# Sampled attention: where the first sequence is loaded, who issues the loads, and where the key copies stand

## The diff under test

The 1 MB of sequence 0, and the branch gates of all sequences (8 small loads), are loaded by SyncE in the attention stage, in its tiles 5 and 6, into buffers made ahead of that stage. The buffers are now of 1, 3 and 4 sequences. In the sample stage SyncE issues the loads of sequences 1 to 7 in order, and ScalarE issues none. ScalarE copies the keys of sequences 4 and 5 ahead of the first exponentials; VectorE copies those of sequence 4 ahead of the first maxima and those of sequence 5 between the maxima and the rest of the softmax. TensorE's order stays as it was.

```diff
--- before.py
+++ after.py
@@ -1185,11 +1185,12 @@
 
         def load_sequence(sp, l, b, kv, done):
 
+
             for n in range(NPAGE):
                 page = sp.value_load(pages[0:1, NPAGE * b + n:NPAGE * b + n + 1], min_val=0, max_val=NPOOL - 1)
                 src = a["cache_nsa_kv"][l][bass.ds(page, 1)].rearrange("o (p t) k g d -> (o p) t (k g d)", t=4)
-                sp.dma_start(kv[32 * n:32 * n + 32, b % 4, 0, :, :], src[:, :, 2 * P:4 * P]).then_inc(done, 16)
-            sp.dma_start(kv[:, b % 4, 1, :, :], a["state_win_kv"][l, b].rearrange("(p t) k g d -> p t (k g d)", t=4)).then_inc(done, 16)
+                sp.dma_start(kv[32 * n:32 * n + 32, 0, :, :], src[:, :, 2 * P:4 * P]).then_inc(done, 16)
+            sp.dma_start(kv[:, 1, :, :], a["state_win_kv"][l, b].rearrange("(p t) k g d -> p t (k g d)", t=4)).then_inc(done, 16)
 
         def keep_window(sp, l, b, done):
 
@@ -1202,14 +1203,15 @@
 
             return [wt.columns(DC, a["w_in"][l][:, C_HG + i * P:C_HG + (i + 1) * P]) for i in range(NHG)]
 
-        def attention_stage(l, pj, kvn, gn, kct, vcn, oa, ob, nhi, nlo, follow):
+        def attention_stage(l, pj, kvn, gn, kct, vcn, oa, ob, nhi, nlo, ahead, gs, follow):
+
 
             NU = HEADS * 4
             names = ("ev_done", "win_out", "tz0", "tz1", "s_done", "max_done", "neg_done", "exp_done", "w_done",
-                                     "p_done", "t_done", "pt_act", "pt_dve", "pv_done", "o_done", "first_cmp")
+                                     "p_done", "t_done", "pt_act", "pt_dve", "pv_done", "o_done", "first_cmp", "ahead_in")
             with stage(nc, *names) as sems, ExitStack() as st:
                 (ev_done, win_out, tz0, tz1, s_done, max_done, neg_done, exp_done, w_done, p_done, t_done, pt_act, pt_dve,
-                 pv_done, o_done, first_cmp) = sems
+                 pv_done, o_done, first_cmp, ahead_in) = sems
                 tz_in = [tz0, tz1]
                 tz = sb("tz", [P, 2, GROUPS, SEQ], at=st)
                 sc = sb("sc", [P, 4, 2 * SEQ + 64], at=st)
@@ -1264,7 +1266,15 @@
                         load_tile(i)
                         if i in (4, 8):
                             load_bias(i // 4 + 1)
+                        if i == 5:
+                            load_sequence(sp, l, 0, ahead[:, 0, :, :, :], ahead_in)
+                        if i == 6:
+                            for n in range(NB):
+                                sp.dma_start(gs[32 * (n % 4):32 * (n % 4) + 32, n // 4, :],
+                                             gate_dram[n].rearrange("(r h) i -> (h i) r", r=3),
+                                             allow_slow_non_contiguous=True).then_inc(ahead_in, 16)
                     sp.wait_ge(win_out, 16 * NB)
+                    sp.wait_ge(ahead_in, 80 + 16 * NB)
 
                 @block.tensor
                 def _(pe):
@@ -1443,18 +1453,18 @@
 
                 wt.base += NT
 
-        def sample_stage(l, pj, kvn, kct, vcn, oa, kv):
-
-            with stage(nc, "in0", "in1", "in2", "in3", "in4", "in5", "in6", "in7", "gs_in", "qbd_done", "kt_done", "ka_done", "kb_done",
+        def sample_stage(l, pj, kvn, kct, vcn, oa, kv, gs):
+
+            with stage(nc, "in1", "in2", "in3", "in4", "in5", "in6", "in7", "qbd_done", "kt_done", "ka_done", "kb_done",
                        "s_done", "sa_done", "mx_done", "neg_done", "exp_done", "w_done", "p_done", "t_done", "ta_done",
                        "tb_done", "pv_done", "sq_done", "ob_done", "ot_done") as (
-                    in0, in1, in2, in3, in4, in5, in6, in7, gs_in, qbd_done, kt_done, ka_done, kb_done, s_done, sa_done, mx_done,
+                    in1, in2, in3, in4, in5, in6, in7, qbd_done, kt_done, ka_done, kb_done, s_done, sa_done, mx_done,
                     neg_done, exp_done, w_done, p_done, t_done, ta_done, tb_done, pv_done, sq_done, ob_done,
                     ot_done), ExitStack() as st:
-                rows_in = [in0, in1, in2, in3, in4, in5, in6, in7]
+                rows_in = {1: in1, 2: in2, 3: in3, 4: in4, 5: in5, 6: in6, 7: in7}
+                seq = [kv[n][:, j, :, :, :] for n, size in enumerate((1, 3, 4)) for j in range(size)]
                 kT = sb("kT", [P, 2, 2, PAST], at=st)
                 qbd = sb("qbd", [P, NB, GROUPS, R, NI], at=st)
-                gs = sb("gs", [P, 2, 3], at=st)
                 sc = [pj[:, Q0 + 2:Q0 + 4, :], pj[:, Q0:Q0 + 2, :]]
                 scc = sb("scc", [P, 2, 32], at=st)
                 pT = sb("pT", [P, 2, 5, P], at=st)
@@ -1474,24 +1484,19 @@
 
                 @block.sync
                 def _(sp):
-                    for b in range(0, NB, 2):
-                        load_sequence(sp, l, b, kv[b // 4], rows_in[b])
-                        if b == 4:
-                            for n in range(NB):
-                                sp.dma_start(gs[32 * (n % 4):32 * (n % 4) + 32, n // 4, :],
-                                             gate_dram[n].rearrange("(r h) i -> (h i) r", r=3),
-                                             allow_slow_non_contiguous=True).then_inc(gs_in, 16)
-                    for b in range(0, NB, 2):
+                    for b in range(1, NB):
+                        load_sequence(sp, l, b, seq[b], rows_in[b])
+                    for b in range(1, NB):
                         sp.wait_ge(rows_in[b], 80)
 
                 @block.tensor
                 def _(pe):
                     def turn_keys(b):
-                        half, j = divmod(b, 4)
-                        pe.wait_ge(rows_in[b], 80)
+                        if b in rows_in:
+                            pe.wait_ge(rows_in[b], 80)
                         for br in range(2):
                             for t in range(4):
-                                mm = pe.transpose(pk[br][:, 0, t * P:(t + 1) * P], kv[half][:, j, br, t, 0:P], ident[:, :])
+                                mm = pe.transpose(pk[br][:, 0, t * P:(t + 1) * P], seq[b][:, br, t, 0:P], ident[:, :])
                         mm.then_inc(kt_done, 1)
 
                     def turn(half):
@@ -1519,7 +1524,7 @@
                         for br in range(2):
                             for t in range(4):
                                 for j in range(4):
-                                    pe.matmul(out[rows[j], :], pT[:, br, t, rows[j]], kv[half][:, j, br, t, P:2 * P],
+                                    pe.matmul(out[rows[j], :], pT[:, br, t, rows[j]], seq[4 * half + j][:, br, t, P:2 * P],
                                               start=False, stop=False)
                         pe.matmul(out, pT[0:NSMP, 1, 4, :], kvn[0:NSMP, 4, 5 * P:6 * P], start=False,
                                   stop=True).then_inc(pv_done, 1)
@@ -1567,15 +1572,13 @@
                         rows = slice(g * DH, (g + 1) * DH)
                         dve.tensor_copy(qbd[rows, :, g, :, :], pj[rows, Q0:Q0 + R, SEQ:T].rearrange("p r (b i) -> p b r i", i=NI)).then_inc(qbd_done, 1)
 
+                    def copy_keys(b):
+                        dve.wait_ge(kt_done, b + 1)
+                        if b >= 2:
+                            dve.wait_ge(s_done, b - 1)
+                        dve.tensor_copy(kT[:, b % 2, 1, :], pk[1][:, 0, :]).then_inc(kb_done, 1)
+
                     def maxima(half):
-                        for j in range(4):
-                            b = 4 * half + j
-                            if b == NB - 1:
-                                copy_turned(0)
-                            dve.wait_ge(kt_done, b + 1)
-                            if b >= 2:
-                                dve.wait_ge(s_done, b - 1)
-                            dve.tensor_copy(kT[:, b % 2, 1, :], pk[1][:, 0, :]).then_inc(kb_done, 1)
                         dve.wait_ge(s_done, 4 * half + 4)
                         for n, (out, src, bias) in enumerate((
                                 (scc[:, half, 0:NCMP], psn[:, 0, 64:64 + NCMP], bias_cmp[:, :]),
@@ -1584,6 +1587,8 @@
                                 (sc[half][:, 0, PAST:PAST + NSMP], psn[:, 0, 0:NSMP], bias_new[:, half, :]),
                                 (sc[half][:, 1, PAST:PAST + NSMP], psn[:, 0, NSMP:2 * NSMP], bias_new[:, half, :]))):
                             dve.tensor_tensor_reduce(out, src, bias, 1.0, 3 * FLOOR, ALU.add, ALU.max, mx[:, half, n:n + 1]).then_inc(sa_done, 1)
+                        if half == 0:
+                            copy_keys(5)
                         dve.wait_ge(sa_done, 5 * half + 5)
                         dve.tensor_copy(m3[:, half, 0:1], mx[:, half, 0:1]).then_inc(mx_done, 1)
                         dve.tensor_tensor(m3[:, half, 1:3], mx[:, half, 1:3], mx[:, half, 3:5], ALU.max).then_inc(mx_done, 1)
@@ -1596,7 +1601,6 @@
                         dve.wait_ge(w_done, 3 * half + 1)
                         dve.reciprocal(wgt[:, half, :], wgt[:, half, :]).then_inc(w_done, 1)
                         dve.wait_ge(w_done, 3 * half + 2)
```

(43 more changed lines are left out.)

## The computation

```python
def gqa_probs_and_apply(q, k, v, bias, mask):          # three branches: compressed, selected, window
    logits = einsum(q, k) * NSA_SCALE + bias
    return einsum(masked_softmax(logits, mask), v)

past = cache_nsa_kv[l][page_table].reshape(n_seq, n_pages * PAGE_SIZE, 4, NSA_GROUPS, NSA_DH)
wkv = jnp.concatenate([win_buf, kv_new[:, :, 4:]], axis=1)
...
o = gates[:, :, 0, :, None] * o_cmp + gates[:, :, 1, :, None] * o_sel + gates[:, :, 2, :, None] * o_win
```

## Baseline

| what | value |
|---|---|
| median of 3 timed runs | 3271.7 us (3270.42 to 3271.8) |
| the profiled execution's own time | 3272.01 us |
| its span in the profile | 3270.2 us |
| mean granted TensorE clock | 0.944 of full speed |
| PE busy | 3015.2 us (92% of the span) |
| DVE busy | 1343.5 us (41%) |
| ACT busy | 967.0 us (30%) |
| sample stage, first layer, stretch 855 to 922 us | PE busy 38.06 us, granted clock 0.73 |
| sample stage, second layer, stretch 2447 to 2522 us | PE busy 42.09 us, granted clock 0.77 |

### Its profile

How to read it: one execution, slowest core, us unless ns; L and a number is a source line. 1 busy time by engine, 2 the same in 40 slices (tenths; PEclk the granted TensorE clock), 3 DMA queues, 4 the chain that set the end, 5 groups by cost and what they waited for, 6 DMA issues and landing times. The chain is left out here.

```text
span 3270.2 us, 58798 instructions
## 1 busy us (share of the span) xinstructions
PE 3015.2 (92%) x24911; PEld 2857.7 (87%) x24911; DVE 1343.5 (41%) x2788; ACT 967.0 (30%) x1599; POOL 57.4 (2%) x32
## 2 busy tenths in 40 slices
PE   6999998999679898999989999888995999899998
PEld 4999998878469898999989999887873998899998
DVE  3332334356355354333342333543553635433334
ACT  2222222344243233222232222332442423322222
POOL 0000000000030000000000000000000300000000
PEclk7999999899889899999989999989997989899999
DMA  6746224431542335333256423263215425233322
GB/s 206 246 134 203 85 81 148 99 116 53 116 124 80 106 118 194 108 87 91 82 171 207 155 85 91 71 186 109 65 37 150 112 67 156 60 93 89 90 85 73
DMA packets 524375, 378.65 MB, mean 116 GB/s; under 512 B 43186, under 2 KB 469576, under 8 KB 522803
## 3 DMA queue, kind: packets, MB, share of 16 engines
q1 hardware_dynamic: 490740, 303.10, 32.4%
q10 hardware_dynamic: 33376, 71.83, 6.3%
HBM read 344.10 MB, written 39.07 MB: 117 GB/s over the span
## 5 line engine op out<-in xcount | busy, mean ns | idle before, releaser
L192 DVE TENSOR_TENSOR w_lo<-w_raw,w_hi 128x1024 fp32r<-128x1024 f32 (+1 forms) x390 | 480.7, 1233 | 1095.3 <-ACT w_hi L187 1095.2
L187 ACT ACTIVATE w_hi<-w_raw 128x1024 fp32r<-128x1024 f32 (+1 forms) x390 | 405.6, 1041 | 1312.9 <-PE pa L204 680.3
L204 PE MATMUL pa<-nhi,w_hi 128*128 128x272 f32 x1408 | 297.1, 292 | 29.1 <-DVE nlo L247 27.3
L204 PE MATMUL pa<-nhi,w_lo 128*128 128x272 f32 x1408 | 293.2, 290 | 0.0
L204 PE MATMUL pg<-nhi,w_lo 128*128 128x272 f32 x1408 | 293.2, 290 | 0.0
L204 PE MATMUL pa<-ghi,w_hi 128*128 128x272 f32 x1408 | 291.8, 288 | 1.3 <-DVE glo L794 1.3
L204 PE MATMUL pg<-nhi,w_hi 128*128 128x272 f32 x1408 | 292.8, 289 | 0.0
L204 PE MATMUL pa<-nlo,w_hi 128*128 128x272 f32 x1408 | 292.3, 289 | 0.0
L204 PE MATMUL pg<-nlo,w_hi 128*128 128x272 f32 x1408 | 292.1, 289 | 0.0
L204 PE MATMUL pa<-ghi,w_lo 128*128 128x272 f32 x1408 | 291.6, 289 | 0.0
L204 PE MATMUL pa<-glo,w_hi 128*128 128x272 f32 x1408 | 290.7, 288 | 0.0
(11 more groups left out here) (352 smaller groups left out, 4613.1 us busy)
## 6 DMA issues: line engine op xcount, KB each, us to landing
w_raw<-in_ffn_w_in SPq DMA_DIRECT2D x352, 192.0 KB, 2.8
ada_raw<-in_ada_w ACTq DMA_DIRECT2D x26, 2048.0 KB, 9.7
w_raw<-in_w_in SPq DMA_DIRECT2D x156, 192.0 KB, 2.9
w_raw<-in_ffn_w_out SPq DMA_DIRECT2D x128, 192.0 KB, 2.7
w_raw<-in_ffn_w_in SPq DMA_DIRECT2D x176, 128.0 KB, 2.9
ada_raw<-in_ada_w SPq DMA_DIRECT2D x10, 2048.0 KB, 15.2
w_raw<-in_ffn_w_out SPq DMA_DIRECT2D x160, 128.0 KB, 2.5
w_raw<-in_w_in SPq DMA_DIRECT2D x94, 128.0 KB, 3.1
```

Of the source, the lines that this page charges most:

```text
L187: act.activation(self.hi[slot][:, 0:k, :], self.raw[slot][:, 0:k, :], ACT.Copy).then_inc(self.hi_done, 1)
L192: dve.tensor_tensor(self.lo[slot][:, 0:k, :], self.raw[slot][:, 0:k, :], self.hi[slot][:, 0:k, :].bitcast(F32), ALU.subtract).then_inc(sel ...
L204: mm = pe.matmul(out[:, half, 0:HALF], w[slot][:, k0 + n, :], x[:, n, half * HALF:(half + 1) * HALF], start=(n == 0 and w is self.hi and x ...
```

## On the chip

About level: a run takes 0.25% less time than it did.

The changed kernel takes 3261.16 us (median; 3254.45 to 3271.53), beside 3270.03 us before in the same set of runs. The ratio is 0.9975, 95% interval 0.9966 to 0.9984: some 8 us less. Timed a second time, in another set, it was 0.9974 (0.9965 to 0.9984).

What follows compares the result with a forecast made beforehand. It took SyncE's issue pace and sequence 7's landing, about 47 us into each sample stage, as the bound. Between nearly 10 us gained and gains of 1 and -1 it took about 4.5 us: 3267.2 us, range 3262 to 3273.

Steps and rivals of the forecast that it cites:

- The time: Whole kernel: 3267.2 us, range 3262 to 3273; chances 0.31 faster by over 0.2%, 0.63 within 0.2%, 0.06 slower.
- the middle between two cases: Both sample stages: between nearly 10 us gained and gains of 1 and -1 us, about 4.5 us taken for both layers.
- the first case: Sample stages: sequence 7's transposes begin when its load lands, about 47 us in, gaining 5.8 + 4.0, nearly 10 us.
- SyncE's pace: Sample stage: SyncE issues seven sequences in a row at 6.2 us each, the last issue ending 43 to 44 us in.
- When sequence 7 lands: Sample stage: sequence 7 lands about 47 us in, with 3.5 us estimated for its 512 KB window load.
- The clock: TensorE in the sample stage: waits of some 3 us before each sequence make the work behind them run at half speed.
- forecast's low case: Sample stage: half speed throughout, sequence 7 starts 49.8 us in, its work about 2 us longer; gains 1 and -1 us.
- The loads moved into the attention stage: Attention stage: 6 us and 4 us of issue fit between tiles about 12 us apart and cost nothing.
- its own bound, 47 us: Sample stage: the landing of sequence 7's load under the single issuer, about 47 us in, as earliest start of its transposes.

## Review

### Why the forecast was too small, and where the larger gain went

The kernel became some 8 us faster (9.2 us in the two profiled sample stages) for one main cause: the change takes waits out of the sample stage (the transposes of sequence 5 no longer stand behind the first softmax, and the first sequence is there at the start). That it did not become faster still has one cause too: the change puts a new limit in, the pace at which one engine issues the loads. The order of the copies alone gave a ratio of 0.9952 (3259.2 us beside 3271.4). The whole change gave 0.9975, some 8 us. The whole change with the issues divided between SyncE and ScalarE again gave 0.9919, 3246.1 us. So the single issuer takes back about 15 us by medians (3261.2 against 3246.1), 18 by the ratios, 10 by the profiled sample stages (137.3 against 126.9).

Point by point:

- The time. Forecast 3267.2 us, with a range down to 3262; measured 3261.16. The direction was right; the size, 4.5 us, was about half of the 8 us measured. The larger chance, 0.63, had been given to a change within 0.2%. The forecast took the middle between two cases: sequence 7 starts as its load lands, at full speed (9.8 us gained), or late and at half speed (0.2). Their middle is 5.0, taken as 4.5. In the profile the stages gained 3.6 + 5.6 = 9.2 us, close to the first case.
- SyncE's pace. Forecast 6.2 us a sequence; measured 6.2 on the mean of six (855.14 to 892.45), 6.0 for most of them (861.64 to 867.67). That this pace sets the end of the stage was right: with the issues divided between two engines sequence 7 began at 40.1 and 43.1 us, in place of 48.1 and 46.8.
- When sequence 7 lands. This term was mis-sized. Forecast 47 us: seven times 6.2, and 3.5 more for the landing. The last window load was issued at 42.0 us, and a window lands 3.5 us after its issue starts (891.09 to 894.60 for sequence 6). So sequence 7 landed at about 45.5 us, an estimate from these two numbers: 1.5 us earlier in each layer.
- The clock. This is the step that failed, with the landing above it. The forecast's low case let the half speed run on through turn(0) and through sequence 7: a start 2.8 us behind the landing, and 2 us more of its own work in each layer. The first part came true in one layer: behind a wait of 3.30 us the eight transposes of sequence 6 took 1.94 us and the four score products behind them 3.62, and sequence 7 started 2.6 us behind its landing, at 48.1 us. In the second layer it was 1.3 us, at 46.8. The second part did not come. Turn(0)'s eight transposes took 1.39 us in the first layer and 1.09 in the second, so the clock was back before they were over; sequence 7's transposes took 1.06 us and its scores 1.96, as before the change. From sequence 7's start to the end the stages took 1.1 us more in one layer and 1.5 us less in the other, 0.4 us less together where the forecast's middle had 2 us more. In the other profile of the changed kernel it was 0.8 us more together.
- What this makes. Against the middle of the two cases, 5.0 us, the earlier landing gave 3.0 us and the missing slow work 2.4, and the later starts behind the landing cost 1.1. That adds up to the 9.2 us within rounding.
- The loads moved into the attention stage: free, as forecast. The first stage that could show it began its loads at 855.14 us, before at 854.85; from the end of the first sample stage to the start of the second, with the second attention stage in it, it was 1519.6 us, before 1521.5.
- What the forecast did not see: that its own bound, 47 us, was one which the change had made. Before, the last load was issued 27.5 us into the stage and sequence 7 waited for copies, not for a load. The forecast weighed the parts as one sum and did not ask what the order would give without the single issuer.

The parts do not add. Early load and single issuer without the new order gave 0.9974, the early load alone 0.9986, the order alone 0.9952. With the old order the single issuer cost nothing that can be measured. Up to the first maxima two issuers brought nothing on the mean, 32.3 and 31.9 us against 30.6 and 32.8: ScalarE, which issued four of the seven sequences, copied keys late, and TensorE waited 3.29 us for one of these copies. Behind the maxima the softmax ahead of sequence 5 set the time: in the first layer sequence 7 began 17.8 us behind them with one issuer and 17.7 with two. With the new order, and with three of the seven sequences issued by ScalarE, the loads decide. How much the order adds under a single issuer stays open: 0 by the ratios, about 2 us by medians, 5 to 7 by the profiled stages.

That the pace of the issuing engine is the limit, and not one DMA queue against two, was tried by taking the reading of page numbers away from SyncE (the sampled outputs are then those of other pages). In the changed kernel the loads moved at 154 GB/s up to the first maxima, with the DMA engines busy half of the time. Without that reading they moved at 248 GB/s through one queue, against 249 with two issuers, and the kernel took 3239.7 us, a ratio of 0.9906. The Trainium skill says the same in "DMA: Bandwidth & Descriptors", section "Rules for kernel authors": spreading DMAs over engines gives no bandwidth, since all run on the same DMA engines, and only saves the issuing engine's time. By the 248 and 249 GB/s this case agrees. Here that time was worth about 15 us, more than the change gained.

### What to carry to other kernels

When loads are moved to one engine, work out its pace (time from one group's first issue to the next group's) times the number of groups, and set that beside the time at which the work needs the last one: here some 6 us times 7 put the last issue at 42 us, where two engines had it at 23. Don't take all issues away from the second engine, but look at which of its copies each issue stands ahead of: with ScalarE issuing three of seven sequences the kernel gained 15 us on the single issuer; with four of seven, under the old order, it gained nothing, and TensorE waited for a copy. Take the parts of a change apart before adding their gains: a reorder is worth little where a load comes last, and a faster load little where an order does.

### What the runs showed of the hardware

- An issue whose source is named by a number read at run time costs the issuing engine more than twice as much as one with a fixed source. The page issues themselves took 0.57 us with the reading and 0.60 without (medians of the first layer), the window issues 0.59 in both, but a sequence of five took 6.0 us with four page numbers read and 3.2 us with none: about 0.7 us for each number ((6.03 - 3.2) / 4), the reading and the address made from it together.
- DMA engines that are half idle land a load quickly (median 2.8 us, share about 0.5), full ones late (median 8 us, share 1.00); with two issuers on the changed kernel the loads again landed late (median 7.7 and 7.5 us), and it was 15 us faster all the same.
- TensorE ran at half speed behind some waits of 2 to 3.3 us and not behind others. Rows of the changed kernel's timeline: the keys of sequence 5 in the first layer, then the keys of sequence 3 with the score products behind them and the keys of sequence 6 in the second. Behind the waits of 2.53 and 3.20 us the eight transposes ran at full speed (1.06 us), and so did the products (1.90); behind the shorter wait of 2.01 us the transposes took 1.62. What decides this was not found.

```profile
888.34 1.06 PE L1499 MATMUL pk<-ident,kv 128*128 128x128 f32 x8 [2.53 <-DMA kv<-in_state_win_kv]
...
2465.59 1.06 PE L1499 MATMUL pk<-ident,kv 128*128 128x128 f32 x8 [3.20 <-DMA kv<-in_state_win_kv]
2466.59 1.90 PE L1554 MATMUL pss<-kT,qbd 128*32 128x512 f32 x4
...
2484.23 1.62 PE L1499 MATMUL pk<-ident,kv 128*128 128x128 f32 x8 [2.01 <-DMA kv<-in_state_win_kv]
```

Sequence 7 of the first layer began 48.1 us into the stage in one profiled execution of the changed kernel and 45.5 in the other; the clock's share of that was not taken apart.
